# Mixer slots with tile scores a slot ahead, PSUM banks in three sets, and tanh merge gates

### What does this kernel compute?

```python
def _mixer(h, conv_buf, h0, S0, p, reset_first):
    z = h @ p['w_in']
    xl, gl, q, k, v, og, lr, mga, mgb = _split_in(z)
    xc, new_conv = _causal_conv(xl, conv_buf, p['lru_conv_w'], p['lru_conv_b'])
    hl, h_last = _rg_lru(xc, h0, ...)            # gates r, i from xc; h = a * h + b along time
    yA = hl.astype(h.dtype) * jax.nn.gelu(gl)
    logit = (lr @ p['gla_w_lr'] + p['gla_b_lr']).astype(jnp.float32)
    log_alpha = (jax.nn.log_sigmoid(logit) / GLA_TAU).reshape(B, T, GLA_HEADS, GLA_DK)
    o, S_fin = _gla(q, k, v, log_alpha, S0)      # by chunks: masked scores @ v + q @ S; S = decay * S + k^T v
    o = _rmsnorm(o, p['gla_norm_g']).astype(h.dtype)
    yB = (o * jax.nn.silu(og)).reshape(B, T, GLA_HEADS * GLA_DV)
    merged = jax.nn.sigmoid(mga) * (yA @ p['w_branch_a']) + jax.nn.sigmoid(mgb) * (yB @ p['w_branch_b'])
    return merged @ p['w_out'], new_conv, h_last, S_fin

x = x + g1 * m      # g1 from the conditioning vector; then h = norm(x), x = x + g2 * ffn(h)
```

### What does the change do?

PSUM has three sets: three banks for the recurrent branch's x (X), two for its gates and gelu (L), three that rotate for heads, tiles, v and output gate (G). A tile's scores are made in the slot ahead of its outputs; state products come before the outputs; square and norm are in the tile's slot, the transposes one slot on. The order is new on every engine, and so are the places of the weights (not shown). In large groups two of eight chunks of merge gates are made in slots 5 and 6. The gates are tanh(x/2) + 1 in place of sigmoid, with the factor of one half put into g1.

```diff
-    RANGES = {"G": (0, 4), "L": (4, 4), "all": (0, 8), "out": (0, 6), "dn": (0, 4)}
+    RANGES = {"X": (0, 1, 2), "L": (3, 4), "G": (5, 6, 7), "H": (3, 5, 6, 7), "all": range(8), "out": range(6), "dn": range(4)}
...
-        TN = [{5: [0, 1], 6: [2], 7: [3], 8: [4, 5]}] * 2 + [{5: [0, 1], 6: [2], 7: [3], 8: [4]}]
+        TN = [{4: [0], 5: [1], 6: [2], 7: [3], 8: [4, 5]}] * 2 + [{4: [0], 5: [1], 6: [2], 7: [3], 8: [4]}]
+        GATES = [{5: [0], 6: [1]}] * 2 + [{8: [0, 1]}]
...
+        def next_tile(g, u):
+
+            if smp(g) and u == 5:
+                return [GROUPS[g][1]]
+            return TA[g].get(u + 1, [])
+
+        def merge_order():
+            return [(0, 0), (1, 0), (0, 1), (1, 1)] + [(m, b) for m in range(2, 8) for b in range(2)]
...
-            AT, was = banks.take_bank(0, ("at", l, g, t), gla_dve, l, g, "atm", t)
+            AT, was = banks.take("G", ("at", l, g, t), gla_dve, l, g, "atm", t)
...
-            KT, was = banks.take_bank(1, ("kt", l, g, t), gla_act, l, g, "kes", t)
...
-            e.wait_ge(*gla_dve.at(l, g, "atm", t))
+            e.wait_ge(*gla_act.at(l, g, "kes", t))
             e.wait_ge(*gla_act.at(l, g, "v", 1, ntile(g) - 1))
             for h in range(4):
                 if h % 2 == 0:
-                    O, was = banks.take_bank(2 + h // 2, ("o", l, g, t, h // 2), gla_dve, l, g, "on", t, h + 1)
+                    KV, was = banks.take("G", ("kv", l, g, t, h // 2), gla_dve, l, g, "S", t, h + 1)
+                    wait_if(e, was)
+                e.matmul(KV[:, (h % 2) * 256:(h % 2) * 256 + 256], lhsT=kes[:, 128 * h:128 * h + 128], rhs=vTM[g][:, t, h * 256:(h + 1) * 256],
+                         start=True, stop=True).then_inc(*gla_pe.up(l, g, "kv", t, h))
+            e.wait_ge(*gla_dve.at(l, g, "atm", t))
+            for h in range(4):
+                if h % 2 == 0:
+                    O, was = banks.take("G", ("o", l, g, t, h // 2), gla_dve, l, g, "on", t, h + 1)
                     wait_if(e, was)
...
-            e.wait_ge(*gla_act.at(l, g, "kes", t))
-            for h in range(4):
-                if h % 2 == 0:
-                    KV, was = banks.take_bank(h // 2, ("kv", l, g, t, h // 2), gla_dve, l, g, "S", t, h + 1)
-                    wait_if(e, was)
-                e.matmul(KV[:, (h % 2) * 256:(h % 2) * 256 + 256], lhsT=kes[:, 128 * h:128 * h + 128], rhs=vTM[g][:, t, h * 256:(h + 1) * 256],
-                         start=True, stop=True).then_inc(*gla_pe.up(l, g, "kv", t, h))
...
-        def act_onorm(e, l, g, t):
+        def act_osq(e, l, g, t):
...
+        def act_ors(e, l, g, t):
+            po = 12 * (t % 2)
...
-            yps, was = banks.take_bank(2 + t % 2, ("yt", l, g, t), gla_dve, l, g, "yB", t)
+            done = ("yt", l, g, t), gla_dve, l, g, "yB", t
+            yps, was = banks.take_bank(7, *done) if smp(g) and t > 2 else banks.take("G", *done)
...
-                ps, was = banks.take("L", ("xl", l, g, u, ci), lru_dve, l, g, "conv", u, ci)
+                ps, was = banks.take("X", ("xl", l, g, u, ci), lru_dve, l, g, "conv", u, ci)
...
         def pe_branches(e, l, g):
             prev = (1, g, 0) if l == 1 else (1, g - 1, 2) if g > 0 else None
             if prev:
-                pe_ss(e, *prev, 1, 7, 7)
+                pe_ss(e, *prev, 1, 7, 4)
             pe_lr(e, l, g, 0)
             pe_xl(e, l, g, 0)
             pe_heads(e, l, g, 0)
             pe_lr(e, l, g, 1)
+            pe_xl(e, l, g, 1)
             for u in range(8):
-                pe_gates(e, l, g, u)
                 pe_gl(e, l, g, u)
-                if u < 7:
-                    pe_xl(e, l, g, u + 1)
+                for t in tiles_at(g, u):
+                    pe_tb(e, l, g, t)
                 for t in TN[g].get(u, []):
                     pe_tn(e, l, g, t)
-                for t in tiles_at(g, u):
+                pe_gates(e, l, g, u)
+                if 0 < u < 7:
+                    pe_xl(e, l, g, u + 1)
+                for t in next_tile(g, u):
                     pe_ta(e, l, g, t)
                 if u == 0:
+                    for t in range(2, ntile(g)):
+                        pe_v(e, l, g, 0, t)
                     pe_heads(e, l, g, 1)
-                elif u < 3:
-                    pe_v(e, l, g, u - 1)
-                elif u < 5:
-                    pe_og(e, l, g, u - 3)
-                for t in tiles_at(g, u):
-                    pe_tb(e, l, g, t)
-                if smp(g) and u == 5:
-                    pe_ta(e, l, g, GROUPS[g][1])
+                elif u == 1:
+                    for t in range(ntile(g)):
+                        pe_v(e, l, g, 1, t)
+                elif u < 4:
+                    pe_og(e, l, g, u - 2)
+                for m in GATES[g].get(u, []):
+                    pe_G(e, l, g, m, "G")
                 for h in heads_s(g, u):
                     pe_sample(e, l, g, h)
...
             for u in range(8):
-                act_tanh_gelu(e, l, g, u)
+                act_gelu(e, l, g, u, [0, 1])
+                for t in tiles_at(g, u):
+                    act_osq(e, l, g, t)
+                act_gelu(e, l, g, u, [2])
+                act_tanh(e, l, g, u)
+                for t in tiles_at(g, u):
+                    act_ors(e, l, g, t)
+                act_exps(e, l, g, u, (lambda ci: act_v(e, l, g, 0, 2 + ci)) if u == 0 else None)
+                if 0 < u < 7:
+                    act_xs(e, l, g, u + 1)
+                for t in next_tile(g, u):
+                    act_kes(e, l, g, t)
                 if u == 0:
-                    act_xs(e, l, g, 1)
-                    act_exps(e, l, g, u)
+                    for t in range(5, ntile(g)):
+                        act_v(e, l, g, 0, t)
                     act_heads(e, l, g, 1)
-                    act_sqrt(e, l, g, u)
-                    continue
-                act_exps(e, l, g, u)
-                for t in tiles_at(g, u - 1):
-                    act_onorm(e, l, g, t)
+                elif u == 1:
+                    for t in range(3):
+                        act_v(e, l, g, 1, t)
                 act_sqrt(e, l, g, u)
-                if u < 7:
-                    act_xs(e, l, g, u + 1)
-                for t in tiles_at(g, u):
-                    act_kes(e, l, g, t)
-                if u < 3:
-                    act_v(e, l, g, u - 1)
-                elif u < 5:
-                    act_og(e, l, g, u - 3)
-                if smp(g) and u == 5:
-                    act_kes(e, l, g, GROUPS[g][1])
+                if u == 1:
+                    for t in range(3, ntile(g)):
+                        act_v(e, l, g, 1, t)
+                elif 1 < u < 4:
+                    act_og(e, l, g, u - 2)
+                for m in GATES[g].get(u, []):
+                    act_G(e, l, g, m)
                 for h in heads_s(g, u):
                     act_sample(e, l, g, h)
-            for t in tiles_at(g, 7) + ([GROUPS[g][1]] if smp(g) else []):
-                act_onorm(e, l, g, t)
+            if smp(g):
+                act_osq(e, l, g, GROUPS[g][1])
+                act_ors(e, l, g, GROUPS[g][1])
...
-            else:
-                dve_heads(e, l, g, 0)
-            dve_conv(e, l, g, 0)
-            for u in range(9):
-                if u == 0:
-                    dve_conv(e, l, g, 1)
-                    dve_heads(e, l, g, 1)
-                    continue
-                for ci in range(3):
-                    dve_scan(e, l, g, u - 1, ci)
-                for t in tiles_at(g, u - 1):
+
+            def conv_0(h):
+                if h < 3:
+                    dve_conv(e, l, g, 0, [h])
+
+            dve_heads(e, l, g, 0, conv_0)
+            dve_conv(e, l, g, 1)
+            dve_heads(e, l, g, 1)
+            for u in range(1, 9):
+                dve_scan(e, l, g, u - 1, 0)
+                for t in tiles_at(g, u):
+                    dve_S(e, l, g, t)
+                dve_scan(e, l, g, u - 1, 1)
+                if u < 8:
+                    for t in TN[g].get(u, []):
+                        dve_yB(e, l, g, t)
+                dve_scan(e, l, g, u - 1, 2)
+                for t in tiles_at(g, u):
                     dve_on(e, l, g, t)
-                for t in tiles_at(g, u):
+                for t in next_tile(g, u):
                     dve_atm(e, l, g, t)
                 if u < 7:
                     dve_conv(e, l, g, u + 1)
-                if u < 8:
-                    for t in TN[g].get(u, []):
-                        dve_yB(e, l, g, t)
-                for t in tiles_at(g, u):
-                    dve_S(e, l, g, t)
-                if smp(g) and u == 5:
-                    dve_atm(e, l, g, GROUPS[g][1])
                 for h in heads_s(g, u):
                     dve_sample(e, l, g, h)
...
+        def act_G(e, l, g, m):
+            for b in range(2):
+                w = BLOCKS[g][b][1]
+                for x in "AB":
+                    wait_if(e, gfs.before("g" + x, l, g, m, b))
```

(116 more changed lines are left out.)

164 lines of the change are left out of this document (77 added, 87 removed).

### Where does the old version spend its time?

The page is one execution under the profiler, slowest core; times in us unless marked ns, Lnnn a source line. Parts: engine busy times, 40 slices in busy tenths (PEclk is TensorE's granted clock), DMA queues, the critical chain, the costliest instruction groups (busy, mean ns, idle before and its releaser), DMA issues.

```text
span 3676.8 us, 58691 instructions; the slowest of 8 cores (3625.4 to 3676.8 us)
## 1 busy us (share of the span) xinstructions
PE 2890.7 (79%) x17960; PEld 1706.4 (46%) x17960; DVE 1937.2 (53%) x4116; ACT 1621.3 (44%) x3227; POOL 515.6 (14%) x879
## 2 busy tenths in 40 slices
PE   3865999875889977599988579987647897745988
PEld 1433556443555534355544345553414564431656
DVE  2665364656346465525556545646643656563374
ACT  3664152665234466414356533436521445641253
POOL 1121100012100012100001110001142000125000
PEclk8987999887999998788999789999758998975999
DMA  7423967432785533244535156455247564416754
GB/s 144 77 51 74 165 121 152 75 70 41 142 163 97 121 62 71 54 95 91 98 81 101 27 115 125 89 121 102 38 132 173 103 117 91 98 37 181 158 100 89
DMA packets 115231, 371.51 MB, mean 101 GB/s; under 512 B 12048, under 2 KB 59376, under 8 KB 100336
## 3 DMA queue, kind: packets, MB, share of 16 engines
q0 software_dynamic: 51456, 284.88, 44.0%
q1 hardware_dynamic: 46064, 66.11, 5.8%
q10 hardware_dynamic: 17408, 16.78, 1.4%
HBM read 615.33 MB, written 37.25 MB: 177 GB/s over the span
## 4 chain that ended last, share of the span: by engine, by line
PE 62%; DVE 12%; issue 9%; ACT 8%; DMA 7%; POOL 2%; DVEq 1%; ACTq 0%; POOLq 0%; SPq 0%
PE ps L461 37%; PE ps L1686 8%; PE ps L1429 4%; PE ps L1518 3%; PE ps L842 3%; DVE R L1140 2%; ACT xT L1190 2%; PE ps L1094 2%; DMA R<-ada_t 2%; DVE R L1231 1%; DVE R L1135 1%; ACT L1190 1%; DMA GF<-sg_s 1%; DMA o_gl<-GF 1%; ACT junk L955 1%
## 5 line engine op out<-in xcount | busy, mean ns | idle before, releaser
L461 PE MATMUL ps<-hT,slab 128*128 128x384 bf16 (+5 forms) x8448 | 1410.9, 328 | 219.7 <-DVE ONB L971 70.5
L461 PEld LDWEIGHTS ps<-hT,slab 128*128 128x128 bf16 x8448 | 832.0, 100 | 783.1 <-issue 322.9
L1637 DVE SCALAR_TENSOR_TENSOR GF<-ps,vecs,GF 128x384 f32<-128x384 f32 (+1 forms) x528 | 301.8, 572 | 222.5 <-ACT GF L1605 154.5
L1686 PE MATMUL ps<-U,slab 128*128 128x384 bf16 (+1 forms) x2112 | 335.1, 318 | 7.1 <-DVE FHo L1647 3.6
L1605 ACT ACTIVATE GF<-ps,vecs 128x384 f32<-128x384 f32 (+1 forms) x264 | 172.3, 653 | 344.9 <-PE ps L461 343.6
L1452 ACT ACTIVATE GF<-ps 128x384 f32<-128x384 f32 (+1 forms) x192 | 89.5, 474 | 445.4 <-PE ps L461 374.5
L1140 DVE SCALAR_TENSOR_TENSOR R<-ps,vecs,R 128x384 f32<-128x384 f32 (+1 forms) x432 | 247.3, 572 | 47.4 <-DVE R L1140 1.4
L1686 PEld LDWEIGHTS ps<-U,slab 128*128 128x128 bf16 x2112 | 206.2, 98 | 126.2 <-issue 10.7
L639 ACT ACTIVATE xb<-xT 128x384 bf16<-128x384 f32 (+1 forms) x192 | 96.5, 504 | 378.6 <-DVE xT L1494 316.5
L1494 DVE SCALAR_TENSOR_TENSOR xT<-ps,modT,xT 128x384 f32<-128x384 f32 (+1 forms) x192 | 109.7, 572 | 274.8 <-PE ps L1686 223.3
L1463 DVE TENSOR_TENSOR GF<-GF,ps 128x384 f32<-128x384 f32 (+1 forms) x192 | 102.1, 532 | 280.5 <-PE ps L1429 209.3
(11 more groups left out here) (186 smaller groups left out, 3793.4 us busy)
## 6 DMA issues: line engine op xcount, KB each, us to landing
slab<-w_up POOLq DMA_DIRECT2D x66, 1024.0 KB, 9.0
slab<-w_qv POOLq DMA_DIRECT2D x36, 1024.0 KB, 12.9
slab<-w_dn POOLq DMA_DIRECT2D x48, 704.0 KB, 6.9
slab<-w_ab POOLq DMA_DIRECT2D x48, 640.0 KB, 7.7
slab<-w_xl POOLq DMA_DIRECT2D x24, 992.0 KB, 9.5
slab<-w_gl POOLq DMA_DIRECT2D x24, 992.0 KB, 11.0
R<-ada_t POOLq DMA_DIRECT2D x40, 512.0 KB, 10.4
R<-w_mg POOLq DMA_DIRECT2D x36, 512.0 KB, 9.2
```

Source lines behind the costliest of these rows:

```text
L461: mm = e.matmul(out[:, :w], lhsT=wv[:, k, col0:col0 + 128], rhs=src[:, k, c0:c0 + w], start=k == 0, stop=k == kc - 1)
L1637: op = e.scalar_tensor_tensor(out=cv[:, :pw], in0=ps[:, j:j + pw], scalar=wj, in1=cv[:, :pw], op0=MUL, op1=ADD)
L1686: mm = e.matmul(ps[:, :w], lhsT=wv[:, k, :], rhs=actT[g][:, k, c0:c0 + w], start=k == 0, stop=k == 21)
```

### How fast was the old version?

| what | value |
|---|---|
| median of 3 runs (lowest to highest) | 3662.23 us (3643.72 to 3940.0) |
| the profiled execution | 3678.53 us |
| its span on the slowest core (all cores) | 3676.8 us (3625.4 to 3676.8) |
| mean granted TensorE clock of the cores | 0.884 to 0.894 |
| TensorE busy | 2890.7 us, 79% |
| VectorE busy | 1937.2 us, 53% |
| ScalarE busy | 1621.3 us, 44% |
| GpSimd busy | 515.6 us, 14% |

### What happened to the run time?

The kernel now needs 2.9% less time.

The changed kernel takes 3546.85 us (median of 4 runs, 3538.75 to 3553.61) against 3659.52 us, a ratio of 0.9705 with a 95% interval of 0.9665 to 0.9746: 108 to 113 us less, about half of the 240 us forecast.

The account below looks back on a forecast made before the run. VectorE's work per slot was taken as the floor. Gains of 50 us in four large groups and 20 in two small ones, 240 in all, off 3662 gave about 3420 us, with 3310 to 3560 in 8 of 10 cases.

Parts of the forecast that it names:

- Mixer slots of the large groups: Four large groups' mixers: 40 us from seven later slots plus 10 us ahead of the merge, 50 us in each group.
- The floor for late slots: Late mixer slots of 33.00 us: VectorE's work, 18.35 to 20.45 us, with hand-overs leaves some 23 us.
- Early slots: Early mixer slot of 30.00 us: falls to about 25 us, with 23.77 us of TensorE work in it.
- the strongest way to slower: Mixer slots: fewer banks tie TensorE to ScalarE and VectorE; 3 us net loss in 48 slots, about 3805 us; slower 0.07.
- Gate chunks in slots 5 and 6: Large groups: chunks fill idle time in these slots, taking about 10 us off the 42.00 us stretch ahead of the merge.
- Small groups: The two small groups, whose sample slots wait for GpSimd: 20 us gained in each.
- I count nothing for the merge: Merge behind the mixer: no gain counted for its granted clock of 0.81, as VectorE still leaves TensorE idle in late slots.
- The clock: Granted TensorE clock, 0.81 in the merge against 0.89 in the early slot: nothing counted for it.

### Why was the prediction half right?

The main cause of the gain: tile scores made one slot ahead, with the order of work that goes with it, took TensorE's waits out of the mixer (the stage with the eight slots). With the scores put back into the tile's own slot, the kernel took 3671 to 3678 us, slower than before the change (3651 to 3655) and 128 us slower than the changed kernel; the six mixers, 1843.1 us in sum before and 1639.4 after the change, took 1769.3. The other 74 us that the mixers won are not parted among the norm in the slot, the rotating banks and the gate chunks that left their end. The main cause that the gain is 113 us and not 240: the merges behind the mixers got 80 us longer in sum (508.9 to 588.7 us), since they wait for weights, and on the way there for VectorE.

- **Mixer slots of the large groups: right in sum, not in the parts.** The forecast was 50 us in each of four passes, 200 in all: 40 in the seven later slots and 10 in the stretch ahead of the merge. The mixers got shorter by 48.5, 43.4, 46.2 and 45.2 us, 183 in all. The floor for late slots was read well: 23 us said, 24.30 measured in one, with VectorE busy 20.32 us of it. But measured from one slot's recurrent gates to the next, only the three late steps got shorter, by 23 to 25 us a pass together; the four early ones got longer by 5 to 9. The two ends of the mixer, ahead of the first slot's gates and from the last slot's gates on, gave 27 to 31 us a pass, of which the two gate chunks that left are 7 to 13 (so much longer the mixers got with the chunks put back). That the sum came out near 50 is in part luck.
- **Early slots: wrong.** The slots in which the output gate fills TensorE were to fall from 30 to 25 us; one took 32.40. TensorE has 26.92 us of work in it, counted at 23.77, so 25 was out of reach at that clock (0.89 in both), and it waits for ScalarE: the output gate products stop at three banks until ScalarE has taken them (32.4 us over the span), and the gelu's at two banks (52.0 us). Of the strongest way to slower, banks that tie TensorE to ScalarE, that part is real; how much of the 5 to 9 us a pass by which the early steps grew it makes is not parted from the new order.
- **Gate chunks in slots 5 and 6: the 10 us a pass fell.** They do fit into idle time there; but at the mixer's end, where they stood, they had filled TensorE's wait for the last normalised output and the time until weights arrive. Now TensorE idles 5.89 us there and 9.34 us behind the merge's first product. With the merge's banks moved off one that a late tile still holds, and gate weights asked for earlier, the kernel ran at 0.9605 of the time before with the chunks in the slots, and at 0.9588 with them back at the end and gate weights asked for ahead of all else: within the noise they are worth nothing in the slots.
- **Small groups: 20 us each fell.** Their mixers won 9.3 and 11.3 us. Their last two slots, which hold the samples, and the mixer's end take 138.9 us in one pass for 139.4, with TensorE waiting for GpSimd 85.9 us for 92.8 in both passes together; their merges lost 10.3 and 8.4, so nothing is left.
- **"I count nothing for the merge": this is the step that failed, 80 us of the 127 missing.** The merge was taken as TensorE's own work behind the change, at its old length; its weights were not in the sum. They have lost their lead: on one core the first request for gate weights left 17 to 22 us ahead of the mixer's end, and now leaves 6.0 to 6.4 us ahead of it in the large passes and 0.9 us behind it in the small ones.
  - In passes 1 and 2 (28.6 us) the memory queues are full besides, 0.95 and 0.97 of the time (0.90 and 0.95 before); from the first request for gate weights to the merge's end it takes 120.1 and 124.3 us on one core, 118.8 and 122.1 before, so a faster mixer only waits longer. With a quarter of the modulation weights loaded there, the kernel took 27 us less, and these merges 9.5 and 11.5 us less. The Trainium skill, DMA: Bandwidth & Descriptors, "Issuing engines are not separate DMA queues", says that requests run on the same 16 memory engines whichever engine of the core started them; no run here asked for these weights from another engine.
  - In passes 3 and 4 (32.3 us) requests for gate weights stand behind a wait of 28.39 us for another buffer, and a product falls on a bank still held. Moving the banks alone gave nothing (0.9702 for 0.9705: 9.3 us of waiting went over to the weights); moving them and asking earlier gave 36 us (0.9605), with these two merges 20 us shorter.
  - In passes 5 and 6 (18.7 us) the same requests stand behind one whose place the gate weights still hold; that much is read from the traces. With the gate weights asked for ahead of all else and the gate chunks back at the mixer's end, TensorE was busy through a merge again and it had its old length, 83.4 us in the third pass and 70.8 and 69.7 in the small ones, on the cores that had the full clock there (one trace).
- **The clock** was left out of the sum. It rose in the slots (0.69 to 1.00 in a late one) and fell in the third merge, to 0.92. The merge read at 0.81 before the change was no good example: on six of eight cores that merge took 83.4 us before, and on core 0 it ran at 1.00. The stretch of 122 us that was read for it was of a core at 0.81 and reached 21 us past the merge.

What stays open: how much of the 128 us is the mask's hand-over and how much the order of banks that moves with it; what the norm in the slot and the rotating banks are worth alone; what the tanh gates alone do (ScalarE loads its function tables 184 times for 188, at 1.28 us, so little by that way); and why the first pass's merge still takes 104.5 us (core 0) with a quarter of the modulation weights, where it took 96.5 before the change with all of them.

### What carries over to other kernels?

When a stage gets shorter, look at what the next stage waits for besides this engine: when its weights are asked for, what stands ahead of the request in the same list, and whether the queues are already full. A filler is worth what it covers at the new place less what it leaves open at the old one: here that was nothing. A bank or buffer wait that is last only by a little is not worth removing alone; see which wait comes next.

### What did the hardware show that was not expected?

With all eight cores at work, memory queues that are busy 0.95 to 0.97 of the time moved 171 to 174 GB/s on one core, with tiles of 512 to 1024 KB. And a wait costs more than its length: after 9.34 us idle, eight products took 2.72 us at a granted clock of 0.50, for 1.47 at 1.00.
